# Dilated attention on one Trainium2 core: the softmax's division moved from VectorE into a TensorE product with a diagonal

## The edit

For each unit, VectorE still makes one over the row sum, but no longer scales the 128x512 probabilities. Pool multiplies the identity by that column and so makes a diagonal of 128x128, two buffers deep. TensorE's four transposes become four matmuls, with the unscaled probabilities as the stationary operand and the diagonal as the moving one. The maximum is taken with its sign turned, so the separate negation is gone. The split of panel `n0 + 38` is moved on ScalarE from ahead of `exp(last)` to behind `copy_p` of unit 24, and on VectorE from behind `bias(last)` to behind `invert` of unit 25 (`last` is 24).

```diff
+        da.diag = da.take(2 * P).rearrange("p (b n) -> p b n", b=2)
-        da.take(2 * 2 * S - 2 * UNITS - 6)
+        da.take(2 * 2 * S - 2 * UNITS - 6 - 2 * P)
...
+                def diagonal(u):
+
+                    pool.wait_ge(rden_ready, u + 1)
+                    if u >= 2:
+                        pool.wait_ge(pt_ready, u - 1)
+                    pool.tensor_scalar(da.diag[:, u % 2], ident[:, :], da.stat[:, 3, u:u + 1], None,
+                                       ALU.mult).then_inc(diag_ready, 1)
...
                     pool.dma_start(da.bias[:, u % 3], src).then_inc(bias_loaded[u % 3], 16)
+                    if u >= 3:
+                        diagonal(u - 3)
+                for u in range(n_units - 3, n_units):
+                    diagonal(u)
...
                 copy_p(last - 1)
-                split(n0 + 38)
                 exp(last)
                 copy_o(last - 2)
...
                     copy_p(u - 1)
+                    if u == last + 1:
+                        split(n0 + 38)
...
-                    v.reduce_max(da.stat[:, 0, u:u + 1], da.sc[:, u % 3], AX.X).then_inc(max_ready, 1)
-                    v.wait_ge(max_ready, u + 1)
-                    v.tensor_scalar(da.stat[:, 1, u:u + 1], da.stat[:, 0, u:u + 1], -1.0, None,
-                                    ALU.mult).then_inc(neg_ready, 1)
-
-                def scale_p(u):
+                    v.reduce_max(da.stat[:, 1, u:u + 1], da.sc[:, u % 3], AX.X, negate=True).then_inc(neg_ready, 1)
+
+                def invert(u):
                     v.wait_ge(p_ready, u + 1)
                     v.reciprocal(da.stat[:, 3, u:u + 1], da.stat[:, 2, u:u + 1]).then_inc(rden_ready, 1)
-                    v.wait_ge(rden_ready, u + 1)
-                    v.tensor_scalar(da.sc[:, u % 3], da.sc[:, u % 3], da.stat[:, 3, u:u + 1], None,
-                                    ALU.mult).then_inc(p_scaled, 1)
...
                 bias(last)
-                split(n0 + 38)
                 for u in range(last + 1, n_units + 1):
                     if u < n_units:
                         bias(u)
-                    scale_p(u - 1)
+                    invert(u - 1)
+                    if u == last + 2:
+                        split(n0 + 38)
...
                 def values(u):
-                    t.wait_ge(p_scaled, u + 1)
+                    t.wait_ge(diag_ready, u + 1)
...
                     for i in range(4):
-                        last = t.transpose(bank[6][:, i * P:(i + 1) * P], da.sc[:, u % 3, i * P:(i + 1) * P], ident[:, :])
+                        last = t.matmul(bank[6][:, i * P:(i + 1) * P], da.sc[:, u % 3, i * P:(i + 1) * P], da.diag[:, u % 2],
+                                        start=True, stop=True)
                     last.then_inc(pt_ready, 1)
```

More of the change, by code:

```diff
@@ L233, in build @@
         sc_biased = sem("sc_biased")
-        max_ready = sem("max_ready")
         neg_ready = sem("neg_ready")
@@ L237, in build @@
         rden_ready = sem("rden_ready")
-        p_scaled = sem("p_scaled")
+        diag_ready = sem("diag_ready")
         pt_ready = sem("pt_ready")
@@ L1754, in dilated_mixer @@
                     scale_due(panels[0])
-                    scale_p(u)
+                    invert(u)
                     for p in panels[1:]:
```

## The program it belongs to

```python
sc = einsum(q, k) * (e ** -0.5)
sc = where(allowed, sc + bias, -1e30)
m = max(sc, axis=-1, keepdims=True)
p = exp(sc - m)
den = sum(p, axis=-1, keepdims=True)
o = einsum((p / den).astype(v.dtype), v)
lse = (m + log(den))[..., 0]
...
wts = softmax(stack(lses, axis=0), axis=0)
o = einsum('gbsh,gbshe->bshe', wts, stack(outs, axis=0))
return o.reshape(b, s, ATTN_OUT) @ w_o
```

## Baseline

| | |
|---|---|
| median of 3 runs | 2568.35 us (2564.71 to 2571.17) |
| profiled execution | 2566.55 us, span 2564.7 us |
| mean granted TensorE clock | 0.984 |
| TensorE busy | 2461.8 us, 96% |
| VectorE busy | 1779.2 us, 69% |
| ScalarE busy | 1260.5 us, 49% |
| Pool busy | 223.3 us, 9% |
| chain that ended last | PE 86%, DVE 8%, ACT 4%, issue 2% |

### One profiled run, no edit

How to read it: one execution, slowest core, us unless ns; L and a number is a source line. 1 busy time by engine, 2 the same in 40 slices (tenths; PEclk the granted TensorE clock), 3 DMA queues, 4 the chain that set the end, 5 groups by cost and what they waited for, 6 DMA issues and landing times.

```text
span 2564.7 us, 54629 instructions
## 1 busy us (share of the span) xinstructions
PE 2461.8 (96%) x23198; PEld 2404.3 (94%) x23198; DVE 1779.2 (69%) x2300; ACT 1260.5 (49%) x1508; POOL 223.3 (9%) x246
## 2 busy tenths in 40 slices
PE   7999769999999899999999999999999999999998
PEld 7999669999999899989999999999999998999998
DVE  5998956666555666666666669976667667986665
ACT  5444534335666553344344346565335335675433
POOL 5000150003000100000000000600000000330000
PEclk9999889999999999999999999999999999999999
DMA  5553024556677735535555544434555554434553
GB/s 217 181 197 126 19 84 167 194 196 196 172 188 175 161 133 196 193 130 188 188 179 202 190 172 163 142 132 171 191 195 184 194 195 154 156 136 154 188 189 126
DMA packets 65839, 430.76 MB, mean 168 GB/s; under 512 B 8288, under 2 KB 11360, under 8 KB 15904
## 3 DMA queue, kind: packets, MB, share of 16 engines
q1 hardware_dynamic: 58864, 410.30, 44.7%
q0 software_dynamic: 6000, 17.46, 4.6%
q10 hardware_dynamic: 832, 0.92, 0.1%
HBM read 426.45 MB, written 1.15 MB: 167 GB/s over the span
## 4 chain that ended last, share of the span: by engine, by line
PE 86%; DVE 8%; ACT 4%; issue 2%; DMA 0%; DVEq 0%; ACTq 0%
PE psum L2018 26%; PE psum L2020 26%; PE psum L2019 25%; DVE w_lo L1332 2%; ACT w_hi L847 1%; PE psum L2063 1%; PE psum L2228 1%; PE psum L2134 1%; PE psum L2377 1%; PE psum L2365 1%; PE psum L2355 1%; PE psum L2321 0%; PE psum L2117 0%; DVE h L1351 0%; PE psum L2502 0%
## 5 line engine op out<-in xcount | busy, mean ns | idle before, releaser
L2018 PE MATMUL psum<-h_hi,w_hi 128*128 128x256 f32 x4320 | 1210.9, 280 | 16.8 <-DVE h_lo L1376 9.6
L2019 PE MATMUL psum<-h_lo,w_hi 128*128 128x256 f32 x4320 | 1200.4, 278 | 0.0
L2020 PE MATMUL psum<-h_hi,w_lo 128*128 128x256 f32 x4320 | 1200.1, 278 | 0.0
L1332 DVE TENSOR_TENSOR w_lo<-raw,w_hi 128x2048 fp32r<-128x2048 f32 x387 | 888.5, 2297 | 370.2 <-ACT w_hi L847 370.0
L847 ACT ACTIVATE w_hi<-raw 128x2048 fp32r<-128x2048 f32 x387 | 741.5, 1917 | 820.3 <-PE psum L2020 820.2
L2018 PEld LDWEIGHTS psum<-h_hi,w_hi 128*128 128x128 f32 x4320 | 815.1, 189 | 26.5 <-issue 20.7
L2019 PEld LDWEIGHTS psum<-h_lo,w_hi 128*128 128x128 f32 x4320 | 815.3, 189 | 0.5 <-issue 0.5
L2020 PEld LDWEIGHTS psum<-h_hi,w_lo 128*128 128x128 f32 x4320 | 814.7, 189 | 0.0
L2018 PE MATMUL psum<-act_hi,w_hi 128*128 128x256 f32 x1536 | 425.5, 277 | 0.7 <-DVE act_lo L1895 0.7
L2020 PE MATMUL psum<-act_hi,w_lo 128*128 128x256 f32 x1536 | 424.4, 276 | 0.0
L2019 PE MATMUL psum<-act_lo,w_hi 128*128 128x256 f32 x1536 | 424.3, 276 | 0.0
(11 more groups left out here) (334 smaller groups left out, 2359.6 us busy)
## 6 DMA issues: line engine op xcount, KB each, us to landing
raw<-in_panels SPq DMA_DIRECT2D x387, 1024.0 KB, 4.8
arena<-bias_by_distance POOLq DMA_DIRECT2D x32, 384.0 KB, 6.1
x<-in_x SPq DMA_DIRECT2D x1, 1024.0 KB, 5.8
arena<-in_s_cbd POOLq DMA_DIRECT2D x4, 256.0 KB, 3.0
arena<-in_s_b SPq DMA_DIRECT2D x1, 1024.0 KB, 15.4
arena<-in_s_c SPq DMA_DIRECT2D x1, 1024.0 KB, 17.3
hidden<-in_s_cbd POOLq DMA_DIRECT2D x4, 256.0 KB, 3.0
arena<-arena POOLq DMA_DIRECT2D x32, 32.0 KB, 1.9
```

Source lines behind the costliest of these rows:

```text
L1332: v.tensor_tensor(w_lo[:, s, :], raw[:, s, :], w_hi[:, s, :].bitcast(F32), ALU.subtract).then_inc(lo_ready, 1)
L2018: t.matmul(o, w[0], xin[0], start=start, stop=False, skip_group_check=True)
L2019: t.matmul(o, w[0], xin[1], start=False, stop=False, skip_group_check=True)
L2020: return t.matmul(o, w[1], xin[0], start=False, stop=stop, skip_group_check=True)
```

## Measured

The edit cost 0.6% of the run time.

| | before | after |
|---|---|---|
| median, 6 runs each | 2568.66 us (2564.34 to 2571.17) | 2583.53 us (2580.45 to 2584.55) |
| span of the profiled execution | 2564.7 us | 2582.7 us |
| TensorE busy | 2461.8 us | 2481.5 us |
| VectorE busy | 1779.2 us | 1757.9 us |
| Pool busy | 223.3 us | 239.8 us |

The changed kernel is slower: ratio 1.006, 95% interval 1.0049 to 1.0071, 14.9 us between the medians. VectorE's busy time fell by 21.3 us and TensorE's rose by 19.7 us.

The account below looks back on a forecast made before the run. TensorE was taken to set the time, busy 200.25 of 201.00 us in the dilated stage's first part. Extra records (+16 us) less the gain kept from the moved split (1 us) gave +15 us: 2583 us, range 2574 to 2590.

Parts of the forecast that it names:

- The place of the limit: First part of the dilated stage: TensorE busy 200.25 of 201.00 us sets the time; relieving VectorE there gives nothing back.
- The price of the products: TensorE's turning by the diagonal, each unit: eight records, four more, about 0.5 us per unit, 16 us for 32 units.
- The moved split: At the tail, 2.28 us of VectorE put behind the bias: scores start about 2.2 us earlier, 1 us kept.
- Pool's diagonal: Between row sum and transpose: an estimated 0.3 us replaces a 0.49 us scaling, so the chain stays about as long.
- The prediction's way to a faster kernel: Products cost no more than transposes, earlier scores keep TensorE's clock up in the tail: 2563 us; faster by over 0.3%: 0.03.

## Afterwards

### Why the prediction was right, and where a step of it missed

**The main cause.** The change made the kernel 14.9 us slower because TensorE, which is busy for all of the time in which units 0 to 23 run, got twice the records for turning the probabilities. A transpose of 128x128 in float32 leaves one record, a float32 matmul of the same size leaves two of the same length, and a unit's four went from 0.59 to 1.09 us. With nothing but the transposes replaced by products with the plain identity, the kernel before took 2582.3 us beside 2567.5, 14.7 us more and so as much as with the whole change. With everything changed but the products, and VectorE's scaling kept, it took 2569.8 beside 2569.5. The Trainium skill's "FP8 and Floating Point Precision", section "TensorE Precision Notes", counts 4 passes for true float32; by that, an estimate is 4 x 128 columns at 2.4 GHz or 0.21 us a product, and the trace agrees roughly, as a product took 0.27 us (1.09 / 4). The Trainium skill's "TensorE: Matmul & The Clock Gate", section "Terms", gives transpose mode a gain of 4x in float32; the trace doesn't agree: the products took 1.85 times as long as the transposes (1.09 / 0.59).

**The place of the limit: right.** The prediction read from the stretches of the kernel before that TensorE alone sets the time for 24 of 32 units, and that what VectorE is relieved of there is worth nothing. In the stretch with these 24 units VectorE's busy time fell by 14.75 us, and the stretch grew by 10.97 us.

**The price of the products: right in mechanism, about 1 us too large.** It was worked out by counting records of a float32 product elsewhere in the same trace, where four records take 0.68 us, as 0.5 us a unit and 16 us in all. The extra is 0.50 us for a group seen by itself (1.09 - 0.59), but 0.46 us a unit over the stretch (10.97 / 24), and 14.7 us for all 32. The prediction was helped by its rounding: four more records at its own 0.14 us each are 0.56 us a unit and 18 us in all.

**The moved split: right in size, its reason only in part.** The split of one weight panel on VectorE (2.3 us) was moved out of a wait of TensorE at the start of the tail, the last eight units. The forecast was that the scores would start about 2.2 us sooner and that 1 us of that would be kept, as the split would delay later units. The wait went from 4.18 to 1.78 us. The tail kept 0.7 us (with the split put back it was 42.37 us long in place of 41.63) to 0.9 us (with the split moved alone it was 36.76 in place of 37.63). With the split moved alone it did hold up later scores, by 0.74 us; but 2.0 us of the gain were still there at that point, and about 1.1 us were lost behind it, where TensorE's clock was still at 0.50 from 888 to 890 us and had been at 1.00 from 888.2 us on in the kernel before (these later scores start at 886.4 us in both).

**Pool's diagonal: the step that missed, by a factor of two.** The prediction put it at 0.3 us, scaled down from 0.61 us for 128x512 with constants, and so held the way from the row sum to TensorE as long as before. It takes 0.59 us at best, and 0.95 beside a pass of VectorE. From the reciprocal to TensorE's first record it was 0.73 us before (881.94 to 882.67) and 1.26 after (887.59 to 888.85). The size of an operation had been scaled as if it had no fixed part, and one with constants was taken for one with a column of scalars; which of the two accounts for it was not tried. It changed the sum little, as TensorE's matmuls stood idle for Pool once, 0.56 us, and its weight loads twice, 1.8 us, all in the tail. Of two kernels with transposes and the split moved, the one with Pool's diagonal (and the negated maximum) had a tail of 38.2 us and the one with VectorE's scaling 36.8. So the handoff costs about 1.5 us in one execution of each, more than the moved split gives; 0.6 us of that are there by the scores of units 28 and 29 (13.29 against 12.73 us behind the first), and behind them the clock stayed at 0.50 for longer.

**The clock: not kept up in the tail.** The prediction's way to a faster kernel needed TensorE's clock to stay up there. It fell to 0.50 in both kernels, toward the end of 4.18 us without a matmul before, and after waits of 1.78 and 0.56 us in the changed one, and doubled a group from 1.09 to 2.05 us. It was low for longer in the changed kernel: the mean over 20 us was 0.74 before and 0.66 after. Behind the tail the kernel before had another fall (0.57 over 8 us) and the changed one none, and with it the way from the last unit's product with the values to the next layer took 1.2 us less (197.94 against 199.11). No term of the prediction stood for this.

That the sum came out within 1 us is in part luck, as its misses offset: 1 us too much for the products and the 1.2 us less behind the tail, which no term stood for, against about 1.5 us for Pool that was not counted either.

### What to carry to other kernels

Where TensorE is the limit, folding a scale into a transpose is not free in float32: count the records of a plain product and of a transpose in the trace, as a product with a diagonal has two where the transpose has one, and set that against what the other engine saves on the path, not against what it saves in busy time. A step moved out of one wait has to be followed to where it lands, and the clock with it: of 2.4 us won at one wait here, under 1 us reached the end of the stretch. Before work is handed to Pool, look for an operation of the same form and width in the trace, and for what VectorE does at that moment.

### What the runs showed of the hardware that was not expected

- Pool's 128x128 multiplication by a column took 0.59 us with VectorE idle, 0.95 us beside VectorE's subtraction with two inputs in SBUF, 0.89 us beside a 0.49 us scaling of 128x512, and 1.40 us beside both. The Trainium skill's "GPSIMD Engine Reference", section "1. Specifications", says that Pool shares its SBUF interfaces with VectorE, with contention from VectorE instructions with two SBUF inputs or in a two-port mode; the trace agrees, with 0.95 against 0.59 us for the first of these. VectorE's bias operation, which reads one of its inputs from PSUM, ran beside the diagonal without making it longer. In the changed kernel (Pool, then VectorE):

```profile
898.09 0.95 POOL L654 TENSOR_SCALAR arena<-ident,arena 128x128 f32<-128x128 f32 x1 [6.54 <-DVE arena L1743]
...
901.31 0.59 POOL L654 TENSOR_SCALAR arena<-ident,arena 128x128 f32<-128x128 f32 x1 [1.52 <-DVE arena L1743]
...
897.89 0.67 DVE L1747 TENSOR_TENSOR h_lo<-h,h_hi 128x512 fp32r<-128x512 f32 x1
...
901.55 1.00 DVE L1734 SCALAR_TENSOR_TENSOR arena<-psum,arena 128x256 f32<-128x256 f32 x3 [0.35 <-PE psum L2373]
```

- The weight load of a float32 product took 192 ns (median) where that of a transpose of the same 128x128 took 141.
- TensorE kept two paces at the same granted clock of 1.00 and without a wait: in 160 us of the same code it worked through 1414 matmuls in one kernel's execution and 1361 in another's, and the way from the last unit to the next layer, in which they lie, took 5.4 us longer. What sets the pace was not found.
